# Moving the S5 outputs and the transposes of y one slot later in an encoder layer

## The edit

The list of the four slots with S5 outputs begins one slot later (gate slots 11 to 14 in place of 10 to 13), and the list of the four slots with a transpose of y, which is derived from it, moves with it (gate slot 15 and co slots 0 to 2, in place of gate slots 14 and 15 and co slots 0 and 1). All engines read these lists. The reversal into HB is issued by ScalarE in the first slot of the first list.

```diff
 SCAN_TICKS = 12
 M_TICKS = range(S5_TICKS[-1] + 2, S5_TICKS[-1] + 6)
 BLOCK_TICK = SLOT0["gate"] + 2
-Y_TICKS = range(SLOT0["gate"] + 10, SLOT0["gate"] + 14)
+Y_TICKS = range(SLOT0["gate"] + 11, SLOT0["gate"] + 15)
 TURN_TICKS = range(Y_TICKS[-1] + 1, Y_TICKS[-1] + 1 + HT)
```

## The computation

```python
xn = rmsnorm(x, g)
u, x_c, gate_b, gate_c, g = split(xn @ w_in)          # 512, 512, 512, 512, 2048 wide
gates = sigmoid(g + b_gate)
y = s5(u, forward) + s5(u, backward) + s5_d * u       # 32 groups of 16 channels, 64 complex states
y = gelu(y)
s5_out = (y @ w_glu_a) * sigmoid(y @ w_glu_b)
conv_out = (gate_b * conv3(gate_c * x_c)) @ w_conv_out
h = x + (gates[:1024] * s5_out + gates[1024:] * conv_out) @ w_o
h = h + cross_attention(rmsnorm(h), rmsnorm(mem))
h = h + swiglu(rmsnorm(h))
return rmsnorm(h)
```

## Where the time went without the edit

| | before |
|---|---|
| two timed runs | 554.22 and 575.38 us |
| the profiled execution | 552.63 us, its span 550.8 us |
| spans of the cores 0 to 7 | 550.6, 548.2, 550.8, 546.5, 542.9, 550.1, 550.8, 544.1 us |
| granted TensorE clock, cores 0 to 7 | 0.982 to 0.989 of full speed |
| busy, core 2 | TensorE 94%, VectorE 68%, ScalarE 48%, GpSimd 41% |
| chain that ended last, core 2 | TensorE 79%, DMA 8%, VectorE 7%, ScalarE 2%, issue 2% |

### Its profile

How to read it: one execution, slowest core, us unless ns; L and a number is a source line. 1 busy time by engine, 2 the same in 40 slices (tenths; PEclk the granted TensorE clock), 3 DMA queues, 4 the chain that set the end, 5 groups by cost and what they waited for, 6 DMA issues and landing times.

```text
span 550.8 us, 9931 instructions; the slowest of 8 cores (542.9 to 550.8 us)
## 1 busy us (share of the span) xinstructions
PE 519.4 (94%) x3780; PEld 468.6 (85%) x3780; DVE 375.2 (68%) x779; ACT 263.4 (48%) x479; POOL 226.6 (41%) x212
## 2 busy tenths in 40 slices
PE   4899999999799999699989999989999999999993
PEld 3784466668699999698989999989999999999993
DVE  0789568986357798921468676547888888877653
ACT  4436620033466132023744763456866666666550
POOL 4300899999699200000258240016344444430111
PEclk9999999999899999899989999999999999999997
DMA  8998715487843324533476473416676666657621
GB/s 209 301 277 289 234 40 108 101 170 151 173 191 117 117 100 128 206 131 115 154 228 202 145 222 122 139 54 195 210 249 224 226 216 216 224 195 236 230 104 62
DMA packets 32830, 96.56 MB, mean 175 GB/s; under 512 B 4576, under 2 KB 10736, under 8 KB 32784
## 3 DMA queue, kind: packets, MB, share of 16 engines
q1 hardware_dynamic: 27904, 92.46, 52.6%
q10 hardware_dynamic: 4176, 3.32, 4.1%
q0 software_dynamic: 704, 0.16, 0.2%
HBM read 91.31 MB, written 4.62 MB: 174 GB/s over the span
## 4 chain that ended last, share of the span: by engine, by line
PE 79%; DMA 8%; DVE 7%; ACT 2%; issue 2%; SPq 1%; DVEq 0%
PE bank L516 21%; PE bank L480 20%; PE bank L483 9%; PE bank L570 5%; PE bank L470 4%; PE bank L472 4%; PE bank L471 4%; DMA WR<-W_all 3%; DMA U<-scratch_U 3%; PE bank L546 3%; PE bank L625 2%; DMA PA<-a_im 2%; PE bank L808 1%; PE bank L598 1%; PE bank L650 1%
## 5 line engine op out<-in xcount | busy, mean ns | idle before, releaser
L1233 DVE TENSOR_TENSOR WLO<-WR,WHI 128x1024 fp32r<-128x1024 f32 x98 | 120.9, 1237 | 10.3 <-ACT WHI L912 10.3
L912 ACT ACTIVATE WHI<-WR 128x1024 fp32r<-128x1024 f32 x98 | 102.5, 1051 | 15.7 <-DMA WR<-W_all 10.7
L480 PE MATMUL bank<-HNP,WHI 128*128 128x416 f32 x352 | 104.2, 366 | 0.0
L483 PE MATMUL bank<-HNP,WLO 128*128 128x208 f32 x352 | 84.0, 259 | 0.0
L441 POOL TENSOR_TENSOR SUMS<-SUMS,SQS 128x208 f32<-128x208 f32 x20 | 28.6, 1430 | 100.8 <-ACT SQS L1012 100.8
L483 PEld LDWEIGHTS bank<-HNP,WLO 128*128 128x128 f32 x352 | 67.0, 190 | 0.0
L480 PEld LDWEIGHTS bank<-HNP,WHI 128*128 128x128 f32 x352 | 63.1, 188 | 0.1
L354 POOL TENSOR_TENSOR AC<-UP,RB 128x208 f32<-128x208 f32 x22 | 33.0, 1501 | 56.0 <-DVE UP L1593 56.0
L516 PE MATMUL bank<-XN,WR 128*128 128x208 f32 x256 | 49.2, 351 | 4.5 <-DMA WR<-W_all 4.5
L480 PE MATMUL bank<-ACTP,WHI 128*128 128x416 f32 x176 | 52.6, 367 | 0.0
L516 PEld LDWEIGHTS bank<-XN,WR 128*128 128x128 f32 x256 | 46.1, 196 | 6.0 <-DMA WR<-W_all 4.8
(11 more groups left out here) (259 smaller groups left out, 1177.8 us busy)
## 6 DMA issues: line engine op xcount, KB each, us to landing
WR<-W_all SPq DMA_DIRECT2D x149, 512.0 KB, 4.3
XS<-xT SPq DMA_DIRECT2D x8, 513.0 KB, 7.5
U<-scratch_U SPq DMA_DIRECT2D x4, 920.0 KB, 9.0
scratch_U<-UB ACTq DMA_DIRECT2D x28, 115.0 KB, 6.0
MEM<-memT SPq DMA_DIRECT2D x4, 256.0 KB, 6.8
XR<-xT SPq DMA_DIRECT2D x1, 832.0 KB, 14.0
yT<-HR SPq DMA_DIRECT2D x4, 208.0 KB, 2.3
WR<-W_all SPq DMA_DIRECT2D x2, 256.0 KB, 4.3
```

The source lines that it names most:

```text
L480: return mm(out[:, 0:2 * OWN], w[0], x.rearrange("p h t -> p (h t)"), start=first, stop=last)
L483: return mm(out[:, 0:OWN], w[1], x[:, 0], start=False, stop=False)
L912: return nc.scalar.activation(out, in_, ACT.Copy, scale=scale)
L1233: return V.tensor_tensor(out, full, part.bitcast(F32), ALU.subtract)
```

## Measured

Run time went down by 0.63%.

The changed kernel takes 0.9937 of the time before, with a 95% interval of 0.9907 to 0.9966: about 3.5 us less of some 553 us, so about 549.5 us.

A forecast was written before the change was run, and what follows sets the result against it. The prediction took TensorE's order of work, with single waits between, to bound the kernel from gate slots to glu. A gain of 0 to 1 us against 552.63 and 554.22 us gave 553.0 us, within 550.0 to 556.5 us.

The forecast's parts named there:

- the sum: From the gate slots to glu: 0 on core 2, up to -2.9 us on core 6; the kernel 0 to -1 us.
- this step's mechanism: Ahead of the S5 outputs: one more plain gate slot covers 2.9 of core 6's 3.6 us wait for HB.
- core 2 keeps its time, and so does the kernel: Ahead of the S5 outputs: core 2 has no HB wait, gains 0; the slowest core is the metric, span 550.8 us.
- the wait of 2.2 us in glu for MG stays: In glu: this wait hangs on later weight loads, released by the last co slots, so the change gains nothing there.
- 1.1 us was forecast: In front of glu, core 2: last YL ready at 273.4 us, 1.1 us before the co matmuls end at 274.48 us.
- the one that the prediction feared: Start of glu: ScalarE rounds the first tile before the last GELU, the second after; glu 2 to 3 us late, 556 us.
- the two table loads that ScalarE saved: On ScalarE: one GELU falls behind the last gate sigmoid, saving a pair of loads of 1.28 us each, off the path.

## Afterwards

### Why the prediction was partly right

(A slot is the work on one weight tile of 512 KB. TensorE goes through 16 slots of gates, 4 of the convolution's output, co, and 8 of the gated projections, glu; the S5 outputs and the transposes of y stand between them.)

The prediction was no change, 0 to 1 us less, from two steps: a plain gate slot ahead of the S5 outputs covers up to 2.9 us of a wait for the scan on those cores that have it, and nothing on the others, one of which sets the time; and the rest of the path to glu, with a wait of 2.2 us inside glu, stays as it is. The kernel became 0.6% faster (ratio 0.9937, 0.9907 to 0.9966), about 3.5 us. That is more than the sum allowed, and at the lower edge of the stated range of 550.0 to 556.5 us: 0.9937 of the two times that the prediction counts from, 552.63 and 554.22 us, is 549.1 and 550.7 us. If the time is held by the range, it owes that to the range's width and not to the sum.

**The main cause is the end of the scan.** VectorE's 30 scan steps end at a time of their own: the reversed states made from the last one (HB) were ready 42.3 to 43.6 us after the first gate matmul on all 40 cores of the five executions with the whole scan and the outputs at either of these two places. TensorE waited for them, 2.9 us in the mean of the eight cores and up to 6.4 us, before its first S5 output. With the outputs one slot later the wait is 1.0 us in the mean and 3.0 us at most. The stretch from the first gate matmul to the first glu matmul fell from 79.2 to 76.2 us. Moving the outputs alone gave 75.7 us, moving the transposes alone 79.3 us, and cutting six steps from the scan with every slot where it was gave 74.5 us and a ratio of 0.9944. With the scan cut, the moved lists gave 0.9934, the same: once the wait is gone they have nothing to cover. So this step's mechanism held, as did its size on the cores that wait: cores with at most 0.4 us of wait for weights waited 5.0 to 6.5 us for the states with the outputs in the old slots and 2.0 to 3.0 us with the outputs one slot later, and a slot is 2.9 us.

**What the sum left out was the clock behind the wait.** From the first S5 output to glu it took 34.9 us on the three cores that had not waited for the states and 36.1 to 37.4 us on the five that had. On the core with the wait of 6.4 us the matmuls right behind it ran at the lower clock, 4.28 us for a slot that takes 3.08 us. In the mean that was 1.0 us before and 0.4 us after. Waits for weights cost in the same way: on the core that had waited 4.0 us for weights and not for the states, the matmuls lost 2.6 us. Counting half of the matmul time at the lower level of the granted clock as lost, the loss from the first gate matmul to glu was 1.9 us in the mean before and 1.0 us after; less its waits (5.0 and 3.0 us) and this loss, the stretch is 72.3 us before and 72.2 us after. So the waits account for 2.0 us of the 2.9 us gained up to glu, and the clock for most of the rest.

**The step that failed first: "core 2 keeps its time, and so does the kernel".** On a core that waits some 4 us for weights in the gate slots, the move indeed brings nothing: 78.6 and 78.8 us from gate to glu on two such cores before, and 78.7 to 79.9 us on the three with 3.9 to 5.0 us of this wait under the moved lists, where the scan was cut and no core waited for it. With 3.3 us of it a core took 77.5 us before, and with 3.6 us one of the changed kernel took 77.5 us. But the prediction read the slowest core from one execution and made it the rule. Which cores wait for weights differs from one profiled execution to the next, with 0.9 to 3.2 us in the mean of the eight. In the executions that list every core the mean core fell from 547.2 us (21 executions) to 542.3 us (19, not taken beside them).

**The step that failed second: "the wait of 2.2 us in glu for MG stays".** MG is VectorE's product of a glu result and its gate, SG; TensorE waits for it to reuse the result's bank. The wait went from 0.9 to 0.3 us in the mean of the cores, and glu from 23.0 to 22.4 us in the mean and from 25.5 to 22.7 us on the worst core; the two worst before were the two slowest cores of that execution. Moving the transposes alone did the same (22.3 us, worst 22.7 us), and moving the outputs alone left it out (24.0 us, worst 27.4 us), with a ratio of 0.9994, so that neither half of the change by itself was measurably faster. In the three executions with the transposes one slot later (the change, the transposes alone, the change with the scan cut) glu took 21.9 to 22.8 us on all 24 cores; in the three with the transposes in the old slots and ScalarE's order unchanged, 11 of 24 cores took longer than that, up to 27.4 us. The wait hangs on ScalarE, which rounds the fourth glu weight tile ahead of the first glu gate and has to wait for that tile's load: the load ended 5.6 us after the last co matmul on one such core before, 6.1 us with the outputs alone moved, and 3.9 us on a core of the changed kernel. When ScalarE took the first glu gate ahead of that tile, with the transposes left where they were, glu lasted 21.9 us. Why the load lands earlier is in part seen: on all 48 of those cores it was issued 0.03 us behind the last co matmul, but the load of the third tile was issued 3.6 us ahead of that matmul's end with the transposes later and 2.8 us with them in the old slots, since a transpose of 0.6 us now stands between the release of the third tile's buffer and that of the fourth's. That the earlier third load is what lets the fourth land sooner fits this order, but no run here shows it by itself.

**What held.** The last part of y was ready 1.0 us before the co matmuls ended on a core of the changed kernel, where 1.1 us was forecast, so glu did not start late. ScalarE's order was the one that the prediction feared, the first glu tile rounded ahead of the last GELU and the second behind it and a table load, but glu was not late by it: VectorE began the rest of the second tile at 271.70 us on that core, 1.4 us after glu's first matmul, which needs the first tile alone. One slot more would have used the room up: with both lists another slot later every core started glu 3.2 us after the start of the last co matmul (0.03 us in the changed kernel), and the stretch up to glu was 78.2 us. The gain did not need the two table loads that ScalarE saved (1.28 us each): with the outputs alone moved, all table loads there and only the order in glu changed, the two stretches took 98.3 us against 98.7 us in the changed kernel. The Trainium skill, "ScalarE: Activation LUTs", section "What ACT_TABLE_LOAD costs", puts such a load at about 1283 ns; the trace agrees with 1.28 us.

**What stays open.** The stretches explain 3.5 us in the mean of the cores, of the 4.9 us by which the mean core fell. How much of it reaches the slowest core in a given execution also depends on the waits for weights and on the loads ahead of the gate slots (62.3 to 66.0 us from the first state matmul to the first gate matmul, in the mean, without order by lists), and no run separated these. The trace shows where the wait for weights arises: on core 2 before, the weight loads issued just behind one load of 832 KB took up to 12.9 us to land, and TensorE waited 4.5 us; on core 4, where that load landed in 7.6 us, it did not wait. Why the load is slower on one core than on another stays open.

### What to carry to other kernels

Where one engine runs a long chain of dependent steps beside another engine's stream, the place in the stream where the result is needed should come behind the chain's end on the core that has no other wait, as a wait elsewhere hides this one. Look at the waits of every core before calling a gain nothing: the slowest core of one execution is not the slowest of the next. And after a move, look at which loads its slots release and in which order the in-order engine behind them takes them up: here the outputs moved without the transposes gained 2.5 us in the two stretches in place of 3.5 us, and nothing that the slowest core's time shows (ratio 0.9994).

### What the runs showed of the hardware

A wait cost more than its length. In a wait of 6.4 us TensorE's granted clock fell to 0.50 (1.2 GHz) and stayed there for 5.1 us of matmuls behind it; it was 0.77 in the mean of the 15 us that contain the wait's end, and 1.00 (2.4 GHz) before and after them. The two groups of matmuls behind the wait took 2.5 us more than their like at the full clock. After a wait of 1.6 us, on one core of the changed kernel, it took 32.0 us from the first S5 output to glu, as on cores without a wait (32.0 us). In between, length alone did not decide: with the outputs alone moved, waits of 2.5 to 2.8 us on three cores cost nothing more (32.4 us, as on the core without a wait), and waits of 2.5 and 2.9 us on two others cost 1.6 and 1.2 us more (34.0 and 33.6 us).
